# Two blocks projected side by side at the start of a hybrid decoder layer, the shift as a bias, and the last norm in fewer passes

## The edit

- TensorE starts with two blocks: h and C groups of blocks 0 and 1 right behind `mod(0)` and `mod(1)`, from a bf16 copy of the norm *without* the shift (`hcast`, ScalarE). The products of the shift with the weights of h and C (`shift_products`, 64 matmuls of one column) join as per-channel biases (`hbias`, and in `u`). Then `mod(2)`, `mod(3)`, and the shift is added into hT (`hshift` for four chunks of channels, `hadd` for the other four), and the rest of both blocks follows, group by group.
- GpSimd's DMA queue has the order ada 0, 1, h, C, ada 2, 3, v, r, kq, B; w_out and ada 4, 5 follow later. SyncE loads block 1 right behind block 0. The constants come with `vecd`.
- Block 0's attention and norm stand in that prologue; its output projection moves into step 2, and steps 2, 3, 4 take two, three and three chunks of `w_ada`.
- At the end, the last block's y is premultiplied by `final_g` on ScalarE (`a_xg`) while products still run, four multiplications of 512 columns replace eight of 256, the last of the seven adds becomes a second matmul into the same sum, and the stores are four, not two.

```diff
-                e.wait_ge(sem("s_ad%d" % (q if q < 4 else q % 2)), 16 if q < 4 else 16 * (q // 2))
-                rb = adab[q] if q < 4 else adab[q % 2]
+                e.wait_ge(sem("s_ad%d" % (q if q < 4 else (q - 4) % 3)), 16 if q < 4 else 16 * (2 + (q - 4) // 3))
+                rb = adab[q]
...
+            def shift_products():
+                e.wait_ge(sem("d_bias"), 1)
+                for j in range(8):
+                    w, cc = (wh, j) if j < 4 else (wc_, j - 4)
+                    for kc in range(8):
+                        ins = e.matmul(pbs[5][:, j:j + 1], lhsT=w[:, kc, cc * 128:(cc + 1) * 128], rhs=shb[:, kc:kc + 1], start=(kc == 0),
+                                       stop=(kc == 7))
+                ins.then_inc(sem("p_bias"), 1)
...
             def fss(b):
                 T = MB[b][1]
-                e.wait_ge(sem("q_addf"), 7 * (b + 1))
                 if b < 5:
+                    e.wait_ge(sem("q_addf"), 7 * (b + 1))
                     e.wait_ge(sem("a_n2l"), b + 2)
-                else:
+                    e.matmul(pbs[7][:, 0:T], lhsT=ones_f, rhs=naccf[:, 0:T], start=True, stop=True).then_inc(sem("p_fs"), 1)
+                else:
+                    e.wait_ge(sem("q_addf"), 41)
                     e.wait_ge(sem("a_fl"), 5)
-                e.matmul(pbs[7][:, 0:T], lhsT=ones_f, rhs=naccf[:, 0:T], start=True, stop=True).then_inc(sem("p_fs"), 1)
+                    e.matmul(pbs[7][:, 0:T], lhsT=ones_f, rhs=naccf[:, 0:T], start=True, stop=False)
+                    e.wait_ge(sem("a_sqf"), 48)
+                    e.matmul(pbs[7][:, 0:T], lhsT=ones_f, rhs=rl[1][:, 0:T], start=False, stop=True).then_inc(sem("p_fs"), 1)
...
             mod(0, 4)
             mod(1, 5)
             nss(0, 0)
-            mod(2, 6)
-            mod(3, 7)
-            e.wait_ge(sem("s_c4"), 16)
-            for n in range(NB + 1):
+            nss(1, 1)
+            hproj(0, 0)
+            hproj(0, 1)
+            hproj(1, 0)
+            hproj(1, 1)
+            cproj(0, 0)
+            cproj(0, 1)
+            cproj(1, 0)
+            cproj(1, 1)
+            mod(2, 4)
+            mod(3, 5)
+            shift_products()
+            gz(0)
+            vproj(0)
+            gz(1)
+            gate(0)
+            vproj(1)
+            rproj(0, 0)
+            rproj(0, 1)
+            gate(1)
+            rproj(1, 0)
+            rproj(1, 1)
+            nss(2, 5, 256)
+            kqproj(0, 0)
+            kqproj(0, 1)
+            kqproj(1, 0)
+            kqproj(1, 1)
+            kt_att(0)
+            kv(0)
+            omm(0)
+            ss(0, 1)
+            bproj(0, 0)
+            bproj(0, 1)
+            bproj(1, 0)
+            bproj(1, 1)
+            for n in range(2, NB + 1):
...
-                if 1 <= n <= 4:
+                if n in MODS and n > 2:
                     e.wait_ge(sem("a_el"), 2 * n + 2)
-                    mod(2 + 2 * n, 4)
-                    mod(3 + 2 * n, 4, 68)
+                    for i, q in enumerate(MODS[n]):
+                        mod(q, 4, 68 * i)
                 if G:
...
+                    if n == 2:
+                        e.wait_ge(sem("a_oln"), CH(2))
+                        for i, q in enumerate(MODS[2]):
+                            mod(q, 4, 68 * i)
+                        outp(0, 1)
...
+                if b == 5:
+                    e.wait_ge(sem("a_sqf"), 8 * b + j + 1)
+                    e.activation(out=x, in_=x, func=AF.Copy, scale=vec[:, VF + j:VF + j + 1]).then_inc(sem("a_xg"), 1)
...
+            def hcast(n):
+                for half in (1, 0):
+                    e.wait_ge(sem("d_nm"), 2 * n + (1 if half else 2))
+                    e.activation(out=hTb[n][:, 4 * half:4 * half + 4, :], in_=fl(xtp(n) + 4096 * half, 1024).rearrange("p (a b) -> p a b", a=4),
+                                 func=AF.Copy).then_inc(sem("a_hu"), 1)
+
+            def hshift(n):
+                if n < 2:
+                    e.wait_ge(sem("d_mod"), 4)
+                    e.wait_ge(sem("p_C"), 2 * n + 2)
+                else:
+                    e.wait_ge(sem("d_nm"), 5)
+                    e.wait_ge(sem("p_B"), 2)
+                for kc in range(4):
+                    ins = e.activation(out=hTb[n % 2][:, kc, :], in_=fl(xtp(n) + 1024 * kc, 256), func=AF.Identity, bias=modT[:, 1, kc, 0:1])
+                ins.then_inc(sem("a_hu"), 1)
+
+            def hbias(n):
+                e.wait_ge(sem("d_bias"), 2)
+                e.wait_ge(sem("a_h"), 2 * n + 2)
+                for i in range(2):
+                    for cc in (2 * i, 2 * i + 1):
+                        h = fl(hinp(n) + cc * 1024, 256)
+                        ins = e.activation(out=h, in_=h, func=AF.Identity, bias=bias_t[:, cc:cc + 1])
+                    ins.then_inc(sem("a_hb"), 1)
+
...
             e.wait_ge(sem("q_ms"), 1)
             nsq(0)
+            nsq(1)
             nln(0, 0)
-            for n in range(NB + 1):
+            hcast(0)
+            nln(1, 1)
+            hcast(1)
+            hc(0)
+            hc(1)
+            hshift(0)
+            hbias(0)
+            hshift(1)
+            gzc(0)
+            hbias(1)
+            vc(0)
+            elc(0)
+            nsq(2)
+            gzc(1)
+            vc(1)
+            eqc(0)
+            elc(1)
+            erc(0, 0)
+            erc(0, 1)
+            nln(2, 5, 256)
+            eqc(1)
+            erc(1, 0)
+            erc(1, 1)
+            kzc(0)
+            osq(0)
+            ors(0)
+            hshift(2)
+            for n in range(2, NB + 1):
...
+            def shift_bf():
+                e.wait_ge(sem("d_mod"), 4)
+                e.tensor_copy(out=shb, in_=modT[:, 1, :, 0]).then_inc(sem("d_bias"), 1)
+
+            def bias_copy():
+                e.wait_ge(sem("p_bias"), 1)
+                e.tensor_copy(out=bias_t, in_=pbs[5][:, 0:8]).then_inc(sem("d_bias"), 1)
...
+                if n < 2:
+                    e.wait_ge(sem("a_hb"), 2 * n + i + 1)
+                    for q in range(2):
+                        ins = e.scalar_tensor_tensor(out=up_[:, 2 * i + q, 2:258], in0=ps[:, q, :], scalar=bias_t[:, 4 + 2 * i + q:5 + 2 * i + q],
+                                                     in1=hin[:, q, :], op0=ALU.add, op1=ALU.mult)
+                    ins.then_inc(sem("d_u"), 1)
...
-            gate_weights()
             modv(0, 4)
             modv(1, 5)
             modscale(0, VN1, 2)
             nm(0)
-            modv(2, 6)
-            modv(3, 7)
+            nm(1)
             spread_wgz()
-            e.wait_ge(sem("s_c2"), 16)
-            e.wait_ge(sem("s_c4"), 16)
-            e.wait_ge(sem("s_c5"), 16)
-            for n in range(NB + 1):
+            gate_weights()
+            modv(2, 4)
+            modv(3, 5)
+            shift_bf()
+            bias_copy()
+            u(0, 0)
+            u(0, 1)
+            gzs(0)
+            z(0)
+            scan(0)
+            u(1, 0)
+            u(1, 1)
+            gzs(1)
+            srf(0, 0)
+            srf(0, 1)
+            scan(1)
+            nm(2)
+            qf(0)
+            kf(0)
+            att(0, 0)
+            att(0, 1)
+            srf(1, 0)
+            srf(1, 1)
+            S(0, 0)
+            S(0, 1)
+            om(0, 0)
+            om(0, 1)
+            qf(1)
+            kf(1)
+            yc(0, 0)
+            yc(0, 1)
+            z(1)
+            yc(1, 0)
+            yc(1, 1)
+            for n in range(2, NB + 1):
...
-            for kc in range(8):
-                yf(5, kc)
+            T = MB[5][1]
+            x8 = r3(fl(X2O[1], 8 * T), 8)
+            e.wait_ge(sem("a_nf"), 6)
+            for q in range(4):
+                e.wait_ge(sem("a_xg"), 2 * q + 2)
+                x = x8[:, 2 * q:2 * q + 2, :]
+                e.tensor_tensor(out=x, in0=x, in1=V(naccf[:, 0:1], [[0, 2], [1, T]]), op=ALU.mult).then_inc(sem("d_y"), 1)
...
+                if i < 3:
+                    for k0 in (4, 6):
+                        e.tensor_tensor(out=hTb[i % 2][:, k0:k0 + 2, :], in0=xt[:, k0:k0 + 2, :], in1=V(modT[:, 1, k0, 0:1], [[17, 2], [0, T]]),
+                                        op=ALU.add).then_inc(sem("q_h"), 1)
+                    return
...
-            for q in range(4):
-                ada(q)
+            ada(0)
+            ada(1)
             e.dma_start(out=wgz.rearrange("p a b -> p (a b)"), in_=w_gz).then_inc(sem("s_w6"), 16)
-            for g in range(6):
+            for g in (1, 2):
+                e.dma_start(out=fl(W0 + g * 8192, 4096, BF16), in_=w_in[g]).then_inc(sem("s_w%d" % g), 16)
+            ada(2)
+            ada(3)
+            for g in (0, 3, 4, 5):
...
-            for q in (4, 5):
-                e.wait_ge(sem("p_mod"), q - 3)
-                ada(q)
-            e.dma_start(out=fl(WO0, 4096, BF16), in_=w_out[0]).then_inc(sem("s_wo"), 16)
-            e.dma_start(out=fl(WO0 + 8192, 4096, BF16), in_=w_out[1]).then_inc(sem("s_wo"), 16)
```

(92 more changed lines are left out.)

383 lines of the change are left out of this document (225 added, 158 removed).

## The program it belongs to

```python
mod = (jax.nn.silu(c) @ w_ada + b_ada)[:, None, :]
sh1, sc1, g1, sh2, sc2, g2 = jnp.split(mod, N_MOD, axis=-1)
h = rmsnorm(x, norm1_g) * (1 + sc1) + sh1
proj = h @ w_in                                  # 1024 -> 3088
q, k, v, gz, r, bg, cg, hin = jnp.split(proj, idx, axis=-1)
logd = jax.nn.log_sigmoid(gz @ w_gate_up + b_gate) / GATE_NORM
o, gla_new = gla_recurrence(q, k, v, logd, gla_state)
o = rmsnorm(o, gla_norm_g) * jax.nn.silu(r)
u = cg * hin
z = sum(w_conv[j] * u_full[:, j:j + L] for j in range(CONV_K))   # u_full: state, then u
out = jnp.concatenate([o, bg * z], axis=-1) @ w_out
x = x + g1 * out
h = rmsnorm(x, norm2_g) * (1 + sc2) + sh2
x = x + g2 * (jnp.square(jax.nn.relu(h @ w_up)) @ w_down)
y = rmsnorm(x, final_g)
```

## Where the time went without the edit

| what | us |
|---|---|
| time, median of 3 (lowest, highest) | 881.99 (881.9, 882.5) |
| the profiled execution: its own time | 890.69 |
| span of the profiled core (6), the slowest; all: 872.9 to 889.1 | 889.1 |
| TensorE busy | 813.7 (92%) |
| VectorE, ScalarE, GpSimd busy | 408.3, 315.9, 235.5 |
| DMA, share of 16 engines: GpSimd's queue, SyncE's queue | 26.1%, 13.2% |
| TensorE busy in 0 to 36, in 36 to 40, in 40 to 53 us | 4.04, 1.00, 7.16 |
| TensorE busy in 53 to 79 us, in four stretches of 6, 6, 6 and 8 | 3.87, 3.65, 4.09, 3.93 |
| TensorE busy in 84 to 119, in 119 to 154 us (35.00 each) | 34.95, 34.95 |
| DMA share in the stretches up to 84 us | 0.95 to 1.06 |
| chain of what ended last: TensorE, DMA | 79%, 12% |

### Profiler output for the unedited kernel

The page is one execution under the profiler, slowest core; times in us unless marked ns, Lnnn a source line. Parts: engine busy times, 40 slices in busy tenths (PEclk is TensorE's granted clock), DMA queues, the critical chain, the costliest instruction groups (busy, mean ns, idle before and its releaser), DMA issues.

```text
span 889.1 us, 16966 instructions; the slowest of 8 cores (872.9 to 889.1 us)
## 1 busy us (share of the span) xinstructions
PE 813.7 (92%) x6093; PEld 565.7 (64%) x6102; DVE 408.3 (46%) x863; ACT 315.9 (36%) x624; POOL 235.5 (26%) x254
## 2 busy tenths in 40 slices
PE   0267999999899999899999999999999999999995
PEld 0145888888677777656655656565656565665884
DVE  0324757658739573834323632353144515431622
ACT  1033534623635333533333442244135313521411
POOL 4422454443345443302231021112102120202001
PEclk9999999999988888889999999999999999999998
DMA  9999966283231404898892300030002001100101
GB/s 158 192 173 210 176 158 101 82 179 96 97 98 49 143 20 88 137 190 141 195 161 50 143 2 1 1 142 1 1 36 107 2 1 58 62 1 1 72 2 48
DMA packets 22594, 79.47 MB, mean 89 GB/s; under 512 B 2160, under 2 KB 13296, under 8 KB 15984
## 3 DMA queue, kind: packets, MB, share of 16 engines
q0 software_dynamic: 5328, 37.78, 26.1%
q1 hardware_dynamic: 17184, 40.60, 13.2%
HBM read 96.04 MB, written 20.12 MB: 131 GB/s over the span
## 4 chain that ended last, share of the span: by engine, by line
PE 79%; DMA 12%; issue 2%; POOL 2%; DVE 2%; ACT 2%; another core or an unknown queue 1%; DVEq 0%; POOLq 0%; ACTq 0%; SPq 0%
PE pb L528 24%; PE pb L546 22%; PE pb L286 16%; PE pb L463 7%; DMA mem<-w_in 5%; DMA mem<-w_down 4%; PE pb L327 3%; DMA x1d<-mem 2%; PE pb L426 2%; DMA mem<-x1d 1%; PE pb L316 1%; PE pb L299 1%; PE pb L556 1%; POOL mem L1256 0%
## 5 line engine op out<-in xcount | busy, mean ns | idle before, releaser
L528 PE MATMUL pb<-mem 128*128 128x384 bf16 (+1 forms) x1536 | 243.0, 320 | 0.0
L546 PE MATMUL pb<-mem 128*128 128x384 bf16 (+1 forms) x1536 | 237.6, 317 | 1.6 <-DMA mem<-w_down 1.6
L528 PEld LDWEIGHTS pb<-mem 128*128 128x128 bf16 x1536 | 151.5, 99 | 90.4 <-issue 2.5
L546 PEld LDWEIGHTS pb<-mem 128*128 128x128 bf16 x1536 | 150.1, 98 | 88.2 <-issue 2.9
L286 PE MATMUL pb<-mem 128*128 128x256 bf16 (+1 forms) x1440 | 168.0, 279 | 12.0 <-DMA mem<-w_in 10.8
L286 PEld LDWEIGHTS pb<-mem 128*128 128x128 bf16 x1440 | 139.4, 102 | 39.0 <-issue 19.4
L1120 DVE SCALAR_TENSOR_TENSOR mem<-pb,mem 128x384 bf16<-128x384 f32 (+1 forms) x192 | 102.2, 535 | 127.1 <-ACT mem L703 127.1
L703 ACT ACTIVATE mem<-pb 128x384 f32<-128x384 f32 (+1 forms) x192 | 90.1, 472 | 138.9 <-PE pb L528 90.9
L1132 DVE SCALAR_TENSOR_TENSOR mem<-pb,mem 128x384 f32<-128x384 f32 (+1 forms) x40 | 23.6, 591 | 145.2 <-PE pb L546 145.2
L710 ACT ACTIVATE mem<-mem 128x384 f32<-128x384 f32 (+1 forms) x48 | 24.2, 504 | 176.4 <-DVE mem L1132 142.4
L1346 POOL TENSOR_TENSOR mem<-mem 128x384 f32<-128x384 f32 (+1 forms) x36 | 34.3, 952 | 143.5 <-ACT mem L710 143.5
(11 more groups left out here) (130 smaller groups left out, 703.1 us busy)
## 6 DMA issues: line engine op xcount, KB each, us to landing
mem<-w_ada POOLq DMA_DIRECT2D x12, 1024.0 KB, 17.0
mem<-xpT SPq DMA_DIRECT2D x8, 1024.0 KB, 10.6
mem<-w_up POOLq DMA_DIRECT2D x8, 1024.0 KB, 13.9
mem<-w_down POOLq DMA_DIRECT2D x8, 1024.0 KB, 23.8
mem<-x1d SPq DMA_DIRECT2D x5, 1536.0 KB, 7.0
yT<-mem SPq DMA_DIRECT2D x10, 768.0 KB, 3.5
mem<-w_in POOLq DMA_DIRECT2D x6, 1024.0 KB, 56.6
x1d<-mem SPq DMA_DIRECT2D x10, 512.0 KB, 4.4
```

Source lines behind the costliest of these rows:

```text
L528: ins = e.matmul(pbs[f % 4][:, 0:T], lhsT=w[:, kc, :], rhs=h2T[b % 2][:, kc, 0:T], start=(kc == 0), stop=(kc == 7))
L546: ins = e.matmul(pbs[4 + g % 3][:, 0:T], lhsT=w[:, k, :], rhs=aT[:, k, 0:T], start=(k == 0), stop=(k == 31))
```

## Expected

Loads were taken to bind until 79 us, then TensorE without gaps from 84 us. A gain of 9 us at the start and 2 at the end, 11 in all, gave 871 us, range 865 to 878.

## Measured

The edit cost 2.7% of the run time.

The changed kernel took 906.72 us (905.31 to 907.51, 4 executions), the kernel before 882.25 us (881.9 to 883.07) beside it: a ratio of 1.0273, with a 95% interval of 1.0259 to 1.0288. It is slower by 24.5 us. In this and the later comparisons, executions in which a whole chip or one of its two dies (cores 0 to 3, cores 4 to 7) ran far longer than in the others of the same kernel are left out: two of 46 with the start of the kernel before (957.8 us, for one), and six of 42 with the changed start.

The account below looks back on a forecast made before the run.

Parts of the forecast that it names:

- What bounds the kernel: Start of the kernel: loads of w_in bind until 79 us; from 84 us on TensorE has no gaps.
- The start's gain: Prologue with two blocks: ends at 101 us where the old kernel stands at 110.2, a gain of 9 us.
- 53 of work: Prologue from the first product: two blocks 45 us, one attention 3.8, two w_ada chunks and shift products about 4.
- The added work: Prologue: two w_ada chunks and the shift products, about 4 us.
- The term for gaps and the low clock: Prologue: 6 us added for block 0's attention steps, the shift's wait for the fourth w_ada chunk, and low-clock first products.
- The end's gain: Kernel's end: four wider multiplications with stores starting under them, and one add out of the chain: 2 us more.
- comes off the end: From 84 us on: TensorE has no gaps, so whatever more it has done by then shortens the total.
- The way to the other side: Late block 1 input and ScalarE's list delay the prologue to 113 us, steps 2 to 4 get gaps: 885 us; slower 0.04.

## Looking back

### Why the prediction was wrong

**What bounds the kernel.** The prediction had loads bind the start until 79 us, and a TensorE without gaps from 84 us on. The first was so in the kernel before, and in the changed one TensorE no longer waits for `w_in` at all (13.0 us before). The second was so only until 224 us (34.9 us of work in each 35); from 224 to 400 us TensorE was busy 166 of 176 us on the slowest core.

**The start's gain.** The prediction put the point at which both first blocks are projected and block 0 is through its attention at 101 us, where the kernel before has done the same work by 110.2: a gain of 9. Measured were 102.1 to 104.4 us, a gain of 6 to 8 us on the eight cores (6.7 on the slowest). The mechanism was right and the size nearly so, but by some luck: two terms were off against each other. Block 1's input was estimated to be there at 33 us and the first product at 42; it was squared at 26.3 us, and the first product came at 36.5. From there it took 67 us, not the 59 allowed (53 of work, 6 of gaps). The added work was about the size given (the two `w_ada` chunks and the shift's products 3.4 us for about 4). The term for gaps and the low clock was mis-sized, 14 us for 6: on the slowest core TensorE was idle for 7.8 of the 67 us, 5.4 of it from 76 us on, mostly between the steps of block 0's attention, and busy for 59.2 where 53 was counted as work, by an estimate because products ran slowly behind idle stretches (the first 32 took 5.7 us for 3.5, which is 2.2 us; the granted clock was 0.94 over the 67 us, which is 4).

**The end's gain.** Forecast 2 us; from the last product to the end it is 8.4 us, where it was 10.9: 2.5 us.

**The step that failed** is that whatever TensorE has done more by then "comes off the end", which takes steps 2 and 3 (the loop's steps in which blocks 2 and 3 are projected) to be as free of gaps as before, and the clock to be the same. Neither held. Against the kernel before, the changed one lost 14.6 us to a granted clock of 0.81 and 9.9 us to waits of TensorE in steps 2 and 3, in place of the 11 us forecast as gained; together they are the 24.5 us:

- *The low clock, about 14.6 us, the larger part.* Three later executions of the changed kernel with no core at 0.81 took 891.9, 892.1 and 893.1 us; eight with four to six cores at 0.81 (from about 100 us on, where there is a trace) took 905.3 to 908.0. The four of the measured result were all of the second kind. The kernel before took 880.9 to 885.4 us in 36 timed executions, and in its one profiled execution, 890.7 us, two cores were at 0.81 from about 246 us on. That the clock is the cost is shown within one execution: with the start kept and block 0's output projection and the chunks 6 to 8 of `w_ada` moved to the front of step 2, the die at full clock ended at 874.5 us and the one at 0.81 at 893.9 (medians of four cores), and the same step took 35.7 us on a core of the one and 42.3 on a core of the other.
- *A stall in step 3, which leaves the full-clock time 9 to 10 us over the kernel before.* Block 0's output projection had moved to the end of step 2, and chunks 6 to 8 of `w_ada` (weights of the modulation, 1 MB each, used in step 3) came in a bunch right ahead of its store. The second half of the store took 24.3 us, block 4's load had to wait for it, ScalarE waited for the load, and TensorE for ScalarE: 10.0 to 16.6 us on the eight cores, after 30 us in which the DMA engines were nearly idle. With the store put ahead of the chunks alone, the wait on ScalarE went and the kernel took 885.2 us at full clock, against 884.4 of the kernel before; TensorE then waited 6.8 us for the chunks. With only the projection moved to the front of step 2 the chunks were still waited for (7.3 us by TensorE). With the chunks issued early as well both of these waits were gone, and the cores at full clock ended at 866.6 to 879.5 us, against 869.5 to 883.3 of the kernel before on that chip: 3 to 4 us less, and not 11.

On one full-clock core of the changed kernel the sum is: 7.4 us early at step 2. Steps 2 and 3 then took 97.0 us, where two steps of 34.85, the projection's 6.99 and one chunk more (0.8) make 77.5: 19.5 us lost, 13.1 of it in that one wait, 4.2 in step 2 (46.1 us for 41.8 of work) and 2.2 in the rest of step 3. That leaves it 12.1 us late; less the 2.5 of the end that is 9.6, near the 9.9 us by which the full-clock time is over the kernel before.

The stall is not all that eats the start's gain. With projection and chunks at the front of step 2 and both stalls gone, step 2 took 49.0 us for 41.8 of work on a full-clock core, and the full-clock cores began step 5 at 222.2 to 224.6 us, level with the kernel before (222.4 to 223.9). The 7 us went in step 2, 3.7 of them in one wait for VectorE, ahead of the products of two chunks of `w_ada` that had moved with the projection. So an order in which the start's gain reaches the end was not found.

**The way to the other side.** The prediction named output projection and chunks, moved into steps 2 to 4, opening gaps, beside a start that ends only at 113 us, with 885 us and a chance of 0.04 for slower. The gaps were the right place with far too small a chance, the late start did not come (103.5 us on the slowest core): what was looked at was TensorE's order, and not which store, load and buffer the moved work holds up. Beyond the first products, no sentence of it asked for the clock, though the page before shows the clock at 0.8 for almost a fifth of the span, and two of the eight cores had it.

**What brings the low clock is open.** It isn't a dense TensorE as such: the kernel before with the h, C, r, k, q and B products of block 0 computed twice was busy 20.0 of every 20 us from 60 us on, and showed 0.81 on no core in eight executions on two chips, while the changed start beside it showed it on one of the two. It isn't the stall of step 3, since it begins at about 100 us, 60 us ahead of it, and stayed when the stall was gone. Nor is it enough that TensorE goes idle and comes back from 0.50: a core of the changed kernel that did so at the same time as the others (0.57 in 92 to 96 us) held 1.00 while four others of the execution fell, and so did six cores of the kernel before near 240 us, where the other two fell. With the idle stretches of the start filled with products that nobody reads, two executions of four ended at 878.8 and 880.5 us and two, with one die at a lower clock, at 894.4 and 920.3; that decides nothing. It also differs between chips, or between the times at which they were used: on one of them nine executions of the changed start (with the store first) never showed it, and on another the same kernel had it in four of four. In all 21 executions of the changed start with cores at 0.81, and in the profiled one of the kernel before, it took neighbours in pairs: cores 0 and 1, 2 and 3, 4 and 5, or 6 and 7. The Trainium skill, in "TensorE: Matmul & The Clock Gate", section "Seeing it yourself", tells of a peak-current limit that takes a whole die to 13/16 of 2.4 GHz. The level agrees (0.81), and with both moves it was one whole die in the profiled execution; in the profiled execution of the kernel before it was two cores of a die while the other two stayed at 1.00, and there the measurement decides.

### What to carry to other kernels

When work moves to a later point, follow what it holds: the store behind it, the load that waits for that store, and the engine whose ordered list has that load's first user in it. A row of DMA shares with an idle stretch followed by a full one, where the later transfers were already possible in the first, is time that can be had. And when an engine-bound kernel gets a denser start on eight cores, look at the granted clock of every core and at several executions before putting a loss on the schedule: here one program had 892 and 907 us, and a change of order that was worth 3 to 4 us at full clock stood 16 us over the kernel before, with half of the cores at 0.81.

### What was not expected of the hardware

- The granted clock has a long stretch at 0.81, between its two levels of 0.50 (1.2 GHz) and 1.00 (2.4 GHz). It cost 14.6 us between executions of one program and 19.4 us between two dies of one execution, and it took cores in pairs of neighbours, other pairs from execution to execution.
- Doubling 160 products of 256 columns in the start, 17.5 us of work by the rate at which 64 of them take 7 us, cost 4 to 5 us (ratios 1.0048 and 1.0061), as most of it ran while the loads were awaited.
- The second half of a 1 MB store landed 3.6 us after its issue with the DMA engines free, and 24.3 us after it behind three 1 MB loads of the other queue.
